# Context and attention tiles turned by DMA, x loads moved behind weight loads, and products put into TensorE's first gap

### What is the reference?

```python
def rms_norm(x, g):
    y = x * lax.rsqrt(jnp.mean(x * x, axis=-1, keepdims=True) + RMS_EPS)
    return y * g

def modulate(h, shift, scale):
    return h * (1.0 + scale[:, None, :]) + shift[:, None, :]

def swiglu(h, w_gate_up, w_down):
    g, u = jnp.split(h @ w_gate_up, 2, axis=-1)
    return (jax.nn.silu(g) * u) @ w_down

# one chunk n of the attention; kb, vb are the 576 keys and values that it sees
scores = jnp.einsum("bqhd,bkhd->bhqk", qc, kb) + bias[None]
scores = jnp.where(valid, scores, NEG_INF)
p = jax.nn.softmax(scores, axis=-1)
out = jnp.einsum("bhqk,bkhd->bqhd", p, vb)        # then @ w_out

def reference(x, c, ...):
    c_act = jax.nn.silu(c)
    for i in range(DEPTH):
        mod = c_act @ ada_w[i] + ada_b[i]
        sh_m, sc_m, g_m, sh_f, sc_f, g_f = jnp.split(mod, N_ADA, axis=-1)
        h = modulate(rms_norm(x, norm_gains[i, 0]), sh_m, sc_m)
        h = short_conv_mixer(h, ...) if i % 2 == 0 else chunked_rel_attention(h, ...)
        x = x + g_m[:, None, :] * rms_norm(h, norm_gains[i, 1])
        h = modulate(rms_norm(x, norm_gains[i, 2]), sh_f, sc_f)
        h = swiglu(h, w_gate_up[i], w_down[i])
        x = x + g_f[:, None, :] * rms_norm(h, norm_gains[i, 3])
    return x
```

### What does the change do?

Three things change. (1) Ahead of the very first input products of the convolution, TensorE does twelve 128 x 512 products of the identity with the first part of `hT` into a PSUM bank that nobody reads. (2) The `x` loads for the blocks 1 to 3 of the first attention tile's residual are sorted behind the last output products of the feed-forward tile 4 in SyncE's order. (3) The inputs of attention tiles 2, 3 and 4, and the first seven of the eight `pair` tiles of each of the four attention tiles, are turned by DMA transposes that SyncE issues, in place of TensorE's transposes and, for the context, ScalarE's copies. The last `pair` of each tile is still turned by TensorE. The tail of the diff has the new function `turn_ctx` of SyncE.

```diff
--- before.py
+++ after.py
@@ -31,11 +31,13 @@
 BY_VECTOR = (("attn", 1), ("ffn0", 4), ("ffn1", 1), ("ffn1", 2), ("ffn1", 3), ("ffn1", 4))
 RING = 6
 NBIAS = 4
+WARM = 12
 DOWN = ((0, 8), (8, 8), (16, 6))
 LAYER_SUB = {"conv": (0, 0), "ffn0": (0, 1), "attn": (1, 0), "ffn1": (1, 1)}
 SOURCE = {"ffn0": "conv", "attn": "ffn0", "ffn1": "attn"}
 KINDS = ("conv", "ffn0", "attn", "ffn1")
-BY_DMA = (("ffn0", 1), ("ffn0", 2), ("ffn0", 3), ("attn", 0))
+CTX_BY_DMA = (1, 2, 3, 4)
+BY_DMA = (("ffn0", 1), ("ffn0", 2), ("ffn0", 3), ("attn", 0), ("attn", 2), ("attn", 3), ("attn", 4))
 
 PARTS = 2
 ADA = [("ada", 0, v, p) for v in range(6) for p in range(PARTS)]
@@ -333,6 +335,10 @@
 HT_BEFORE = last_users()
 
 
+def ctx_by_dma(t, hp):
+    return t in CTX_BY_DMA and hp < KC - 1
+
+
 def by_vector(st, i):
     return st in BY_VECTOR and i % 2 == 1
 
@@ -632,6 +638,7 @@
         self.hT_done = c("hT_done")
         self.hT_by_dve = c("hT_by_dve")
         self.hT_turned = c("hT_turned", 16)
+        self.ctx_turned = [c("ctx_turned%d" % i, 16) for i in range(2)]
         self.v_copied = c("v_copied")
         self.t1_done = c("t1_done")
         self.vpre_done = c("vpre_done")
@@ -711,6 +718,8 @@
     def drained(self, key):
 
         kind = key[0]
+        if kind == "warm":
+            return []
         if kind == "tr":
             return [self.hT_made(key[1], 2 * key[2] + 1)]
         if kind == "pre":
@@ -820,6 +829,11 @@
 
         def cin(item, main):
             _, t, fc = item
+            if item == ("cin", 0, 0):
+                bank = bank_of(("warm",), main)
+                w.wait_ge(*self.hT_made(("conv", 0), 0))
+                for _ in range(WARM):
+                    e.matmul(ps[:, bank, :], lhsT=self.ident[:], rhs=self.hT[:, 0, :], start=True, stop=True)
             W = unit(("cin", fc), item)
             for g in (2, 1, 0):
                 hT_mm(("c", t, fc, g), W, g * 128, main, self.hT_of(("conv", t)), ("conv", t))
@@ -844,6 +858,9 @@
                     if st[0] == "attn":
                         if j == 0:
                             w.wait_ge(self.ctx_done, (st[1], KC - 1))
+                            if st[1] in CTX_BY_DMA:
+                                for hp in (KC - 3, KC - 2):
+                                    w.wait_ge(self.ctx_turned[hp % 2], (st[1], hp))
                         lhsT = self.ctxT[:, j, b * 128:(b + 1) * 128]
                     else:
                         w.wait_ge(self.act_done, st + (j,) if st[0] == "conv" else (st, j))
@@ -921,6 +938,8 @@
 
         def turn_ctx(item):
             _, t, hp = item
+            if ctx_by_dma(t, hp):
+                return
             w.wait_ge(self.norm_done, (t, hp))
             bank = bank_of(item, MAIN1)
             for qb in range(NB):
@@ -1078,6 +1097,10 @@
 
         def ctx(item):
             _, t, hp = item
+            if ctx_by_dma(t, hp):
+                return
+            if t > 1 and t in CTX_BY_DMA:
+                w.wait_ge(mm, ("m2", ("attn", t - 1), 1, NB - 1))
             w.wait_ge(mm, item)
             e.copy(out=self.ctxT[:, hp, :], in_=self.psb(bank[item])[:, 0:512]).then_inc(self.ctx_done.sem, self.ctx_done.add((t, hp)))
 
@@ -1346,8 +1369,12 @@
             e.reciprocal(out=self.st(c + 16, 8), in_=self.st(c, 8)).then_inc(self.sum_inv.sem, self.sum_inv.add((t, hp)))
             w.wait_ge(self.sum_inv, (t, hp))
             w.wait_ge(mm, ("pv", t, 8 * hp + 7))
-            if hp >= 2:
+            if hp >= 2 and ctx_by_dma(t, hp - 2):
+                w.wait_ge(self.ctx_turned[hp % 2], (t, hp - 2))
+            elif hp >= 2:
                 w.wait_ge(mm, ("tc", t, hp - 2))
+            elif hp == 0 and ctx_by_dma(t - 1, KC - 2):
+                w.wait_ge(self.ctx_turned[0], (t - 1, KC - 2))
             e.tensor_tensor(out=self.pair[:, hp % 2, :].rearrange("p (h d) -> p h d", d=64), in0=ps[:, PV1[0], :].rearrange("p (h d) -> p h d", d=64),
                             in1=self.st(c + 16, 8).unsqueeze(2).to_broadcast([128, 8, 64]), op=ALU.mult).then_inc(
                 self.norm_done.sem, self.norm_done.add((t, hp)))
@@ -1602,6 +1629,13 @@
             e.dma_start(out=self.hT[:, :, b * 128:(b + 1) * 128], in_=self.xn[:, b, :], transpose=True).then_inc(
                 self.hT_turned.sem, self.hT_turned.add((st, b)))
 
+        def turn_ctx(t, hp):
+            w.wait_ge(self.norm_done, (t, hp))
+            if t > 1:
+                w.wait_ge(self.mm, ("m2", ("attn", t - 1), 1, NB - 1))
+            e.dma_start(out=self.ctxT[:, hp, :].rearrange("p (b q) -> p b q", q=128), in_=self.pair[:, hp % 2, :], transpose=True).then_inc(
+                self.ctx_turned[hp % 2].sem, self.ctx_turned[hp % 2].add((t, hp)))
+
         def load_bias(t, h):
             if (t, h) < (1, NBIAS):
                 w.wait_ge(self.mm, ("u", ("ffn0", RESIDENT - 1), JC - 1))
@@ -1627,6 +1661,8 @@
             i = BLOCKS.free[before] + 3 if before else -1
             if BLOCKS.later and key == BLOCKS.later[0]:
                 i = max(i, AT[MOD[-1]] + 1)
+            if key[:2] == ("post", ("attn", 1)) and key[2] > 0:
+                i = max(i, AT[("m2", ("ffn0", RESIDENT), 1, NB - 1, 11, JC)] + 1)
             if key[1][0] in SOURCE:
                 i = max(i, AT[("post", (SOURCE[key[1][0]], key[1][1]), key[2])] + 4)
             work.append((i, 2, n, load_x, (key,)))
@@ -1635,6 +1671,9 @@
         work.append((-1, 2, 2 * NB - 0.5, load_crow, ()))
         for i, name in enumerate(KEPT):
             work.append((AT[("u", ("ffn0", 1 + i // 2), 7 + 10 * (i % 2))], 4, i, keep_w, (name,)))
+        for t in CTX_BY_DMA:
+            for hp in range(KC - 1):
+                work.append((AT[("norm", t, hp)], 4, hp, turn_ctx, (t, hp)))
         for st in BY_DMA:
             for b in range(NB):
                 work.append((AT[HT_BEFORE[st]], 1, b, turn, (st, b)))
```

### What did one profiled run look like?

How to read it: one execution, slowest core, us unless ns; L and a number is a source line. 1 busy time by engine, 2 the same in 40 slices (tenths; PEclk the granted TensorE clock), 3 DMA queues, 4 the chain that set the end, 5 groups by cost and what they waited for, 6 DMA issues and landing times. The chain is left out here.

```text
span 1898.7 us, 29523 instructions; the slowest of 8 cores (1884.5 to 1898.7 us)
## 1 busy us (share of the span) xinstructions
PE 1805.7 (95%) x11640; PEld 906.5 (48%) x11640; DVE 1031.2 (54%) x1975; ACT 797.9 (42%) x1552; POOL 245.6 (13%) x491
## 2 busy tenths in 40 slices
PE   2999999999999899999999889999999999999998
PEld 1454444444444444444555435555455554554443
DVE  0566656544436345431775537755677557785442
ACT  3544554322314223244555335654555545553311
POOL 2002112111102111111332210000200001000100
PEclk8999999999999999999999999999999999999999
DMA  9967999988997989569799989534765347533841
GB/s 180 188 167 146 235 179 204 206 163 115 185 149 146 186 140 262 122 198 199 148 191 182 186 290 239 183 112 161 233 234 171 118 166 250 208 113 112 304 160 61
DMA packets 104797, 341.27 MB, mean 180 GB/s; under 512 B 25042, under 2 KB 25170, under 8 KB 87764
## 3 DMA queue, kind: packets, MB, share of 16 engines
q1 hardware_dynamic: 72484, 251.30, 41.7%
q0 software_dynamic: 32176, 88.09, 32.5%
HBM read 379.72 MB, written 69.21 MB: 236 GB/s over the span
## 5 line engine op out<-in xcount | busy, mean ns | idle before, releaser
L818 PE MATMUL ps<-hT,slot 128*128 128x512 bf16 x4512 | 1018.8, 381 | 22.9 <-DVE th L1252 11.8
L818 PEld LDWEIGHTS ps<-hT,slot 128*128 128x128 bf16 x4512 | 427.0, 98 | 518.2 <-issue 14.2
L851 PE MATMUL ps<-slot,act 128*128 128x512 bf16 x1840 | 410.2, 379 | 5.2 <-DVE tres L1299 3.7
L1076 ACT ACTIVATE P<-z,stats 128x640 bf16<-128x640 f32 x256 | 212.0, 828 | 315.3 <-DVE stats L1332 248.1
L851 PEld LDWEIGHTS ps<-slot,act 128*128 128x128 bf16 x1840 | 175.5, 98 | 209.6 <-DVE tres L1299 4.6
L1058 ACT ACTIVATE th<-ps 128x512 f32<-128x512 f32 x198 | 116.5, 588 | 296.1 <-PE ps L818 248.0
L1299 DVE TENSOR_TENSOR tres<-ps,G 128x512 f32<-128x512 f32 x144 | 99.2, 691 | 246.1 <-ACT junk L1048 203.7
L1332 DVE CUSTOM_DVE_ANT_0 z<-ps,bias 128x640 f32<-128x640 f32 x256 | 209.0, 817 | 11.6 <-PE ps L894 7.5
L1252 DVE SCALAR_TENSOR_TENSOR th<-th,ps 128x512 f32<-128x512 f32 x198 | 135.6, 685 | 119.2 <-ACT th L1058 118.3
L1340 DVE COPY PT<-ps 128x640 bf16<-128x640 bf16 x256 | 124.6, 487 | 104.9 <-PE ps L904 104.5
L1262 DVE SCALAR_TENSOR_TENSOR act<-th,ps 128x512 bf16<-128x512 f32 x198 | 136.0, 687 | 57.8 <-PE ps L818 53.2
(11 more groups left out here) (88 smaller groups left out, 1252.4 us busy)
## 6 DMA issues: line engine op xcount, KB each, us to landing
slot<-wbf SPq DMA_DIRECT2D x100, 1024.0 KB, 8.0
x<-x SPq DMA_DIRECT2D x139, 512.0 KB, 8.0
slot<-wunits POOLq DMA_DIRECT2D x28, 1024.0 KB, 19.2
wbf<-wlater POOLq DMA_DIRECT2D x23, 1024.0 KB, 20.4
bias<-bias_t SPq DMA_DIRECT2D x64, 320.0 KB, 4.8
x<-xa SPq DMA_DIRECT2D x28, 512.0 KB, 12.3
slot<-wlater POOLq DMA_DIRECT2D x12, 1024.0 KB, 27.0
x<-wmod POOLq DMA_DIRECT2D x48, 256.0 KB, 9.4
```

Source lines behind the costliest of these rows:

```text
L818: ins = e.matmul(ps[:, bank, :], lhsT=W[:, kc, c0:c0 + 128], rhs=hT[:, kc, :], start=(kc == 0), stop=(kc == KC - 1))
L851: ins = e.matmul(ps[:, bank, :], lhsT=lhsT, rhs=W[:, j - j0, :], start=(j == 0), stop=(j == last - 1))
L1076: e.activation(out=self.P[:, i % 3, :], in_=self.z[:, i % 2, :], func=AF.Exp, bias=self.st(96 + i % 3), scale=-1.0, accum_out=self.st(104 ...
```

### What were the times without the change?

| | us |
|---|---|
| three runs, median (lowest to highest) | 1910.34 (1899.21 to 2225.98) |
| the profiled execution, its own time | 1900.88 |
| its span on the slowest core (all cores) | 1898.7 (1884.5 to 1898.7) |
| PE busy | 1805.7 (95%) |
| DVE busy | 1031.2 (54%) |
| ACT busy | 797.9 (42%) |
| POOL busy | 245.6 (13%) |

### Did it help?

| | before | changed |
|---|---|---|
| median of five runs, us (lowest to highest) | 1902.84 (1899.21 to 2225.98) | 1936.05 (1925.58 to 2243.95) |
| span of the slowest core, us | 1898.7 | 1923.7 |
| mean granted TensorE clock of that core | 0.991 | 0.981 |

What follows compares the result with a forecast made beforehand. TensorE (PE), busy for 95% of the span, was taken to set the end. 17.8 (transposes) + 4 (x loads) + 1 (twelve products) - 9 (stalls) = 14 us off 1,900 to 1,910, giving 1,889 us, range 1,866 to 1,911.

Steps and rivals of the forecast that it cites:

- The price of the wait: Attention tiles 2 to 4: ScalarE waits for four DMA transposes, exponentials behind it; some 3 us stall a tile, 9 in all.
- strongest way to a slower kernel: Transposes queue behind 1 MB weight loads, ScalarE holds exponentials 15 us or more in three tiles, weights delayed: 1,925 us.
- the quiet turns: Input turns priced from attention tile 0: ScalarE stood still 8.46 us, four transposes took 5.48 us to issue.
- The context transposes should be hidden: Attention context turned by DMA: a whole further head pair to land, so no stall was charged.
- The gain of a transpose taken off TensorE: Transposes removed from TensorE in attention: 7.0 us for 96 input ones, 10.8 us for 112 context ones, 17.8 together.
- The x loads: Weight waits at 1,087 to 1,099 us, 6.0 and 2.4 us, behind x loads in SyncE's order; 4 of 8.4 us gained.
- The twelve products: Before the first input products: the clock may rise earlier, first 24 take 7.32 us against 5.34; at most 2, 1 taken.

### Why was the prediction wrong?

The forecast was 14 us of gain, and the kernel lost about 26 us (ratio 1.014, interval 1.0094 to 1.0186). The main cause is the turn of attention tile 2's input by DMA. Its four transposes are issued at 996 us while 1 MB weight loads of GpSimd's software queue are in flight, and they land after up to 33.6 us. ScalarE, which works in program order, waits 33.9 us for them, the exponentials stand behind that wait, and TensorE stops for 34.5 us, after which it is at the lower of its two clocks (granted 0.50 from 1,030 to 1,040 us, that is 1.2 of 2.4 GHz) for its first products. Two experiments show it. With that tile's input alone turned by TensorE again, the ratio fell from 1.014 to 1.005. With the turn left to the DMA and only the software loads moved out of its way, ScalarE's wait fell from 33.9 to 4.8 us and the ratio to 1.005 too. Both intervals (1.0016 to 1.0084 and 1.002 to 1.0081) lie clear of that of the changed kernel.

Point by point:

- **The price of the wait was the step that failed.** The prediction saw that ScalarE would hold the exponentials for the transposes, and priced it from a quiet turn (8.46 us of wait) at 3 us of TensorE a tile. Tiles 3 and 4 were near that: TensorE's longest stops were 3.3 and 3.4 us. Tile 2 cost 34.5 us, more than ten times the price. The prediction named late transposes as its strongest way to a slower kernel, but gave it little weight, expected it alike in all three tiles, and did not look at what the DMA engines did at the three moments of issue: in the kernel before, 1 MB software loads issued near 1,000 us took a median of 42.3 us to land, while the turn that it took its price from landed in 3.1 to 3.9 us.
- **Even the quiet turns did not pay.** The forecast for one such turn was 2.3 us of transposes off TensorE against 3 us of stop. Given back to TensorE, the turns of tiles 3 and 4 made their stretches 2.6 and 5.1 us shorter (means of eight cores; the first is within the spread of the cores, the second is on every core), and the ratio fell from 1.005 to 1.0006, about 8 us, with intervals that overlap. TensorE's clock adds to the stop: in the 10 us around tile 4's stop of 3.4 us the granted clock was 0.75.
- **"The context transposes should be hidden" was wrong in the crowded stage.** The wait of a pair for its buffer was indeed hidden. But the transposes share the DMA engines, and SyncE's queue, with the bias loads. With attention tile 1's context turned by DMA, the bias loads near 1,000 us landed in 26.1 us (median) instead of 13.3, TensorE stopped 4.6 us for scores that waited for the bias and 3.9 us for the context itself. SyncE issued those bias loads in 0.33 to 0.43 us each, so it was their transfer that was late and not their issue; whether the order in the queue or the share of the engines made it so is not shown. That one tile's context given back was worth 9 us: the ratio fell from 1.0006 to 0.9957.
- **The gain of a transpose taken off TensorE was put too high.** The prediction took the busy time of the groups, 2.7 us for the 28 context transposes of a tile. In the quiet stretch from tile 3's to tile 4's output products the gain was 0.7 us: TensorE's busy time fell by only 1.56 us, because transposes overlap what stands beside them, and 1.0 us came back as waits for VectorE's scores. Over the three stretches of tiles 2 to 4 the kernel that keeps only those contexts by DMA is 1.9, 2.4 and 0.7 us quicker than before, 5.0 us together, where 8.1 were taken. For the inputs it took 7.0 us for 96 transposes by the same rule.
- **The x loads were right in mechanism and put too low.** The weight loads that stood behind a waiting x load went out 31 us earlier, and the gap from the gate product to the first output products fell from 12.29 to 3.56 us: 8.7 us for 4 forecast. On the cores whose trace shows both marks it fell from between 11.0 and 12.6 us to 3.6 us. In the changed kernel itself part of that may be due to the long stop, in which the queues drained; the kernel with the inputs of tiles 2 to 4 and tile 1's context back on TensorE has no such stop and shows the same 3.56 us.
- **The twelve products did what was said and were worth nothing measurable.** The first 24 products ran in 5.34 us instead of 7.32, and the third group started at 59.01 us where it had started at 59.03, since it waits for weights. The experiments did not take these products out alone.

The steps from kernel to kernel, at 19 us to 1% of ratio, are: tile 2's turn 17 us, those of tiles 3 and 4 8 us, tile 1's context 9 us, and what is left a gain of 8 us, together 26 us. They add up because each is the difference of two neighbouring ratios, and each ratio has an interval of 4 to 9 us to either side. For the gain that is left, the traces give more than the ratio: 8.7 us of the gap and 5.0 us of the three stretches are 13.7 us, where the ratio's interval (0.9937 to 0.9978) allows 4 to 12; where the rest went is open. The parts are not independent. With tile 2's turn gone, the queue no longer drains during a stop, and the waits for the bias and for tile 1's context come up in its place: 7.2 and 4.8 us on the slowest core, which is most of why 34.5 us of stop gave back only 17.

There were two ways from the late transposes to TensorE: ScalarE's wait, and the loads behind the transposes in SyncE's order. With ScalarE's wait moved some 35 us later in the order, the transposes still held SyncE for 42.2 us, a bias load behind them landed late, and TensorE stopped for 16.7 us instead of 34.5 (ratio 1.0093). So moving the wait alone took away only half of the stop.

The Trainium skill, in the page "Advanced Engine Details and Errata", section "X-Bar Transpose (TRN2)", says that transpose DMAs are as fast as regular DMAs on this chip. The trace agrees where the software loads are moved away: 256 KB a transpose landed in 3.2 to 4.2 us, and a plain bias load of 320 KB beside them in 4.6 us (median). With the software loads in flight both were slow: the first of the four transposes took 33.6 us, and the bias load issued 1 us ahead of it 27.7 us. The Trainium skill, in the page "DMA: Bandwidth & Descriptors", section "Queues, rings and completion order", says that each DMA engine takes turns between the queues that have work. That fits the shares during the stop (1,005 to 1,030 us, packet times of 59.2% of the engines' span for the software queue and 51.6% for SyncE's), but no run here varied the number of queues.

### What carries over to other kernels?

Price a DMA that replaces on-chip work by the state of the DMA engines at each moment of its issue, not by its quietest example, and list everything behind it: the rest of the issuing queue, and all later work of the engine that waits for it in order. Work taken off a busy engine is worth the change of that engine's busy time less the waits that surface, not the sum of its rows: here 0.7 us of 2.7 for the context of one tile. Apply such a change stage by stage; of this one, the x loads, the twelve products and the context of tiles 2 to 4 together gave 0.43%, while the input turns of three tiles and the context of one turned that into a loss of 1.4%.

### What did the runs show of the hardware?

Four DMA transposes of 256 KB each held SyncE's issue for 5.5 us at the quiet turn of attention tile 0 and for 5.8 us at tile 2 with the software loads moved away, for 34.8 us beside 1 MB software loads, and for 42.2 us in the kernel with ScalarE's wait put later; in the changed kernel the slowest single issue took 20.0 us. The later loads of the same issuing engine went out only behind them: the next weight load at 1,031.5 us in the changed kernel. The plain bias loads of the kernel before went out in 0.33 us each in the same place, though they took 10.8 to 22.4 us to land. During the stop the DMA engines were fully busy at low throughput (the row of 1,020 to 1,030 us; the last two columns are the time of their packets as a share of the engines' time, which can pass 1, and GB/s), first the changed kernel, then the kernel before:

```profile
1020.00:1030.00 10.00, 0.00 (x0) 0.00 (x0) 0.00 (x0) 0.00 (x0) 0.00 (x0) 0.50 1.25 117
```

```profile
1020.00:1030.00 10.00, 9.40 (x87) 5.48 (x86) 5.60 (x13) 6.00 (x12) 2.17 (x4) 1.00 1.02 142
```

Over 1,000 to 1,040 us the kernel before moved 176 GB/s at a share of 1.01, and the changed kernel 149 GB/s (the mean of its four rows of 10 us).
